# Attention: where the row-maximum products stand among the projection pieces

### What does this kernel compute?

```python
q = head_rmsnorm((rmsnorm(h) @ w_in)[..., :D])       # also z; k and v come from a shared projection
logits = q @ k.T * scale + c[t] - c[s]                # causal, per head
p = softmax(where(s <= t, logits, -inf))
out = h + ((p @ v) * silu(z)) @ w_out
```

### What was edited?

The halves of a projection piece follow each other with nothing between them. The row-maximum products that stood between the halves go to a new list `mid`, which is emitted after the next group's scores and before this group's weighted sums. In the fifth list of head 0 the two maxima that stood between the halves of q's first piece now stand ahead of the piece, right behind the three sums of squares. The number of instructions and the work of each are the same.

```diff
-            fill = [[] for _ in GROUPS]
+            fill, mid = [[] for _ in GROUPS], [[] for _ in GROUPS]
             if e == 0:
                 fill[0] = [("vrow", 1, 0), ("vrow", 1, 1), ("stackk", 1), ("stackq", 1)]
                 if more:
                     fill[1] = proj(0, 0)
-                    fill[2] = m(2) + proj(0, 1, *m(2))
-                    fill[3] = m(2) + proj(0, 2, *m(2))
-                    fill[4] = ([("sumsq", 0, i) for i in range(3)] + [("den", 1), ("rsq", 0)] + proj(1, 0, *m(2)) + m(1))
-                    fill[5] = m(2) + proj(1, 1, *m(1)) + [("norm", 0)]
+                    fill[2] = m(2) + proj(0, 1)
+                    mid[2] = m(2)
+                    fill[3] = m(2) + proj(0, 2)
+                    mid[3] = m(2)
+                    fill[4] = [("sumsq", 0, i) for i in range(3)] + [("den", 1), ("rsq", 0)] + m(2) + proj(1, 0)
+                    mid[4] = m(1)
+                    fill[5] = m(2) + proj(1, 1) + [("norm", 0)]
+                    mid[5] = m(1)
                     fill[6] = [("maxrow", 1)] + proj(1, 2) + [("gated", 1)]
...
-                fill[3] = [("vrow", 0, 0), ("vrow", 0, 1)] + m(2) + proj(3, 0, *m(2))
-                fill[4] = m(2) + proj(3, 1, *m(2)) + [("gated", 0)]
-                fill[5] = m(2) + [("proj", 3, 2, 0)] + m(2)
+                fill[3] = [("vrow", 0, 0), ("vrow", 0, 1)] + m(2) + proj(3, 0)
+                mid[3] = m(2)
+                fill[4] = m(2) + proj(3, 1) + [("gated", 0)]
+                mid[4] = m(2)
+                fill[5] = m(2) + [("proj", 3, 2, 0)]
+                mid[5] = m(2)
                 fill[6] = m(2) + [("wsplit",)]
...
                 if g + 1 < len(GROUPS):
                     steps += [("scores", e, g + 1)]
-                steps += [("weighted", e, g)]
+                steps += mid[g] + [("weighted", e, g)]
```

### Where does the old version spend its time?

One profiled execution on the slowest core, in us unless ns is written; L12 is line 12 of the kernel. 1 busy time (PEld: TensorE's weight loads), 2 busy tenths in 40 slices (PEclk: granted clock), 3 DMA queues, 4 the chain that ended last, 5 costly groups with the idle time before them and its releaser, 6 DMA issues.

```text
span 1880.9 us, 55776 instructions
## 1 busy us (share of the span) xinstructions
PE 1812.6 (96%) x24247; PEld 1578.4 (84%) x24247; DVE 965.2 (51%) x1864; ACT 945.8 (50%) x1721; POOL 465.6 (25%) x464
## 2 busy tenths in 40 slices
PE   6899999999999999999899999999999999999998
PEld 5798989889898999899798888888888888887676
DVE  6456666666666666666533833443443344334421
ACT  6555454555545464555423645555455555554621
POOL 3323242423324242332500411212121212111000
PEclk9999999999999999999999999999999999999999
DMA  7101010100101010010342200111110111111334
GB/s 251 34 9 45 9 53 9 42 17 21 41 9 51 9 53 9 28 31 9 105 136 76 88 23 23 29 29 30 34 35 24 40 28 30 29 29 30 100 104 136
DMA packets 105362, 88.78 MB, mean 47 GB/s; under 512 B 4065, under 2 KB 96852, under 8 KB 104996
## 3 DMA queue, kind: packets, MB, share of 16 engines
q1 hardware_dynamic: 99400, 65.87, 12.1%
q0 software_dynamic: 2864, 12.34, 2.1%
q10 hardware_dynamic: 2860, 7.02, 1.1%
HBM read 64.43 MB, written 20.80 MB: 45 GB/s over the span
## 4 chain that ended last, share of the span: by engine, by line
PE 87%; DVE 5%; ACT 4%; issue 2%; POOL 1%; DMA 1%; SPq 0%; ACTq 0%; DVEq 0%
PE ps L2115 8%; PE ps L2752 7%; PE ps L2645 6%; PE ps L2116 6%; PE ps L2117 6%; PE ps L2646 6%; PE ps L2647 6%; PE ps L2028 3%; PE ps L2030 3%; PE ps L2029 3%; PE ps L2207 3%; PE ps L2226 3%; PE ps L2721 2%; PE ps L2694 2%; PE ps L2724 2%
## 5 line engine op out<-in xcount | busy, mean ns | idle before, releaser
L2115 PE MATMUL ps<-xh,wh 128*128 128x258 f32 (+1 forms) x1008 | 315.0, 313 | 3.6 <-ACT arena L1190 2.2
L2116 PE MATMUL ps<-xh,wl 128*128 128x258 f32 (+1 forms) x1008 | 286.3, 284 | 0.0
L2117 PE MATMUL ps<-xl,wh 128*128 128x258 f32 (+1 forms) x1008 | 286.2, 284 | 0.0
L2645 PE MATMUL ps<-xh,wh 128*128 128x348 f32 x744 | 253.7, 341 | 4.6 <-ACT arena_b L1446 3.8
L2646 PE MATMUL ps<-xh,wl 128*128 128x348 f32 x744 | 239.1, 321 | 0.0
L2647 PE MATMUL ps<-xl,wh 128*128 128x348 f32 x744 | 239.0, 321 | 0.0
L1973 DVE TENSOR_REDUCE arena_b<-ps 128x1 f32<-128x144 f32 (+4 forms) x224 | 106.5, 506 | 200.5 <-PE ps L2698 180.3
L2115 PEld LDWEIGHTS ps<-xh,wh 128*128 128x128 f32 x1008 | 190.3, 189 | 16.2 <-ACT arena L1190 3.6
L2116 PEld LDWEIGHTS ps<-xh,wl 128*128 128x128 f32 x1008 | 190.8, 189 | 2.0
L2117 PEld LDWEIGHTS ps<-xl,wh 128*128 128x128 f32 x1008 | 190.1, 189 | 0.0
L1149 ACT ACTIVATE arena<-ps,pp 128x257 f32<-128x257 f32 (+1 forms) x128 | 61.1, 478 | 225.6 <-PE ps L2117 225.6
(11 more groups left out here) (320 smaller groups left out, 4538.8 us busy)
## 6 DMA issues: line engine op xcount, KB each, us to landing
wr<-in_w_in SPq DMA_DIRECT2D x33, 512.0 KB, 4.5
wr<-in_kv_w SPq DMA_DIRECT2D x16, 512.0 KB, 4.0
wr<-in_b_w_in SPq DMA_DIRECT2D x16, 512.0 KB, 4.0
arena<-xt_scr SPq DMA_DIRECT2D x8, 522.0 KB, 4.4
xt_scr<-arena POOLq DMA_DIRECT2D x1, 4176.0 KB, 13.5
wr<-in_w_out SPq DMA_DIRECT2D x8, 512.0 KB, 4.2
ob_scr<-arena_b POOLq DMA_DIRECT2D x16, 256.0 KB, 2.9
wr<-in_b_w_out SPq DMA_DIRECT2D x8, 512.0 KB, 5.2
```

The source lines that it names most:

```text
L2115: pe.matmul(bank, wh[:, j, k, :], xh[:, k, t], start=(k == 0), stop=False)
L2116: pe.matmul(bank, wl[:, j, k, :], xh[:, k, t], start=False, stop=False)
L2117: mm = pe.matmul(bank, wh[:, j, k, :], xl[:, k, t], start=False, stop=(k == KO - 1))
L2645: pe.matmul(bank[:, 0:SEG], wh[:, slot, k, :], xh[:, k, t], start=(k == 0), stop=False)
```

### How fast was the old version?

| | |
|---|---|
| median of 3 runs | 1886.25 us (1883.72 to 1886.79) |
| profiled execution's own time | 1883.0 us |
| its span | 1880.9 us |
| TensorE busy | 1812.6 us (96% of the span) |
| VectorE busy | 965.2 us (51%) |
| ScalarE busy | 945.8 us (50%) |
| VectorE reductions of row maxima | 224, 506 ns each on average |
| idle of VectorE ahead of these, ended by the causal matmul | 180.3 us |
| projection matmuls of the attention rounds | 3 x 744, 341, 321 and 321 ns each |

### What was expected?

TensorE, busy 96% of the span, was taken to bound the attention rounds; stalls of 7 x 1.25 = 8.75 us, less about half of at most 3.4 us of restarts, gave 1893 us, range 1885 to 1899 us.

### Faster or slower?

Run time stayed within half a per cent, up by 0.45%.

The changed kernel took 1893.97 us (median of 6 runs, 1892.69 to 1895.48) against 1886.47 us for the kernel before in the same comparison (6 runs, 1883.37 to 1886.96). The ratio is 1.0045, with a 95% interval of 1.0032 to 1.0058: slower by about 7.5 us. The profiled execution took 1895.48 us, with a span of 1893.7 us.

A forecast was written before the change was run, and what follows sets the result against it.

The forecast's parts named there:

- Maxima 4 and 5 behind the weighted sums of a single 16-column unit: Head 0, group 2: TensorE stalls about 0.75 us at maximum 5 until the reductions of maxima 2 and 3 end.
- Maximum 8 behind the sums of squares: Head 0: maximum 8 follows the sums of squares at once and waits about 0.5 us for ScalarE's second logarithm.
- No other new pair waits: The other new pairs have 1.4 to 1.7 us of weighted sums behind them and should not wait.
- Credit for undivided pieces: Slow restarts of divided projection pieces vanish: six per pair of heads, 3.4 us at most in all, about half expected.

### Why was the prediction right?

The main cause of the loss is that TensorE, which sets the time in the attention rounds, twice per pair of heads reaches a row maximum whose bank is not free: the first time VectorE is still reducing the two maxima before it, the second time ScalarE has not yet taken the logarithms of the sums of squares, which use the same two banks. Before the change TensorE had half a projection piece to do there. Seven pairs of heads lose 1.17 us each, 8.2 us, and the kernel went from 1886.47 to 1893.97 us, ratio 1.0045 (1.0032 to 1.0058). The forecast was 1893 us.

- **Maxima 4 and 5 behind the weighted sums of a single 16-column unit: right.** The forecast took the two reductions of maxima 2 and 3 (over 1.63 us after that pair began; the trace after has 1.62) against 0.9 us of work on TensorE and said 0.75 us. With only this pair moved back, a pair of heads went from 91.05 to 90.35 us and the kernel to 1889.14 us: 0.71 us. With the pair left in its new place but its reductions cut from 1.17 to 0.33 us (two maxima of 16 keys traded into the place of those of 400 and 512), 0.65 us came back. So it is the reductions' length, and not the place or a weight load.
- **Maximum 8 behind the sums of squares: right.** The forecast set ScalarE's chain (its second logarithm ends some 0.9 us after TensorE leaves the sums, less 0.4 us by which the maxima that now stand ahead of the sums delay TensorE) and said 0.5 us. The delay came as counted: the logarithms began 1.39 us after the sums before (1395.21 - 1393.82) and 0.96 us after them now (1402.99 - 1402.03). With only this pair moved back the stretch behind the sums went from 16.40 to 16.00 us and the kernel to 1891.19 us: 0.40 us.
- **No other new pair waits: right.** With both pairs moved back and the rest of the change kept, the kernel took 1886.02 us, ratio 1.0001 (0.9992 to 1.0010). The other pairs that moved ahead of weighted sums have 1.3 us or more of those behind them, and the stretch of head 1, where three of them stand, grew by 0.02 us only.
- **Credit for undivided pieces: the mis-sized term.** The forecast counted six slow restarts per pair of heads, 42 of 0.08 us, and gave back about half, 1.7 us, because the cost would partly move with the maxima; the runs show nothing. Its count was too high: a restart is slow only where the last maximum before it ends with a causal matmul, and that holds for three of the six divided pieces. Over the seven pairs of heads 42 projection matmuls stood directly behind a causal matmul before and 21 do after, so 21 x 0.08 = 1.7 us was all that the restarts could give. And none of it came back: head 1, where two divided pieces became whole (one of them with a slow restart), went from 23.20 to 23.22 us in that stretch, and with four whole pieces kept a pair of heads took 89.94 us against 89.88. The average first matmul of a triple did get shorter, 341 to 337 ns, but in these rows the matmul that follows a short causal one is late, and the weighted sums now follow it. In head 1, from the start of the weighted sums to the next maximum, 1442.14 to 1443.46 before (1.32 us) became 1450.75 to 1452.13 (1.38 us). TensorE's timelines, before and after:

```profile
1439.19 0.22 PE L2698 MATMUL ps<-causal,identb 128*128 128x112 bf16 x1
1439.22 0.40 PE L2645 MATMUL ps<-xh,wh 128*128 128x348 f32 x1
...
1442.14 1.88 PE L2752 MATMUL ps<-arena_b 128*128 128x512 f32 x4
1443.46 0.57 PE L2694 MATMUL ps<-kb,qc 67*128 67x16 f32 x1
```
```profile
1450.69 0.23 PE L2705 MATMUL ps<-causal,identb 128*128 128x112 bf16 x1
1450.75 1.94 PE L2759 MATMUL ps<-arena_b 128*128 128x512 f32 x4
1452.13 0.57 PE L2701 MATMUL ps<-kb,qc 67*128 67x16 f32 x1
```

  The slow restart of the half piece behind a short matmul (0.40 us instead of 0.32) is gone, and the weighted sums behind one are 0.06 us longer.
- **The sum.** Forecast: 8.75 us of waits less about 1.7 us, 7 us. Found in the rounds: 7 x (0.71 + 0.40) = 7.8 us of waits, no credit, and some 0.06 us per pair of heads elsewhere. Waits a little too large and a credit that did not come nearly cancelled: the two waits were foreseen in place and size, but that the time came within 1 us of the measured one was partly luck.

### What carries over to other kernels?

Where two buffers alternate between an engine that is full and one that is half idle, ask of each new neighbourhood how much work the full engine has between two uses of a buffer, and set it against the whole return path: here 0.9 us against 1.63 us. The share of busy time answers nothing, since VectorE is 51% busy and still made TensorE wait. And a cost seen at one instruction (here a first matmul that is 0.08 us late behind a short one) can belong to its predecessor: move the neighbour and the cost moves with it (0.06 us at the weighted sums).

### What was not expected?

In the changed kernel's profiled execution TensorE ran slowly for some microseconds in the round before the first pair of heads, where all kernels have the same steps: its matmuls of 348 columns started 0.29 us apart (1100.93 to 1101.22) instead of 0.16, and that stretch took 1.6 us longer. Busy time in windows of this kernel (columns: stretch, its length, PE, PEld, DVE, ACT, POOL with counts, granted clock, DMA share, GB/s):

```profile
1096.00:1100.00 4.00, 3.59 (x19) 2.48 (x17) 2.56 (x5) 0.00 (x0) 0.00 (x0) 1.00 0.00 0
1100.00:1104.00 4.00, 3.88 (x17) 3.54 (x17) 1.15 (x4) 0.00 (x0) 0.00 (x0) 0.59 0.00 0
```

The granted clock of these 4 us is 0.59, a stretch mostly at the lower of its two levels (1.2 instead of 2.4 GHz). Just ahead of it TensorE had started a row of maxima late, one of them 0.24 us late by the idle column (at 1098.40), because they waited for reductions. The kernel before has the same waits there and kept 1.00; with maxima 8 and 9 back it was 0.66 from 1099 to 1104 us, and with the other three experiments 1.00. What decides it was not tried and stays open; it does not touch the comparison of the rounds, whose clock was 1.00 in every profile.
